# Moving twelve v sums ahead of the third tile's u, and four ahead of the sample's u, in an expert-gather schedule

**Profiler page.** How to read it: one execution, slowest core, us unless ns; L and a number is a source line. 1 busy time by engine, 2 the same in 40 slices (tenths; PEclk the granted TensorE clock), 3 DMA queues, 4 the chain that set the end, 5 groups by cost and what they waited for, 6 DMA issues and landing times. The chain is left out here.

```text
span 2959.4 us, 31624 instructions
## 1 busy us (share of the span) xinstructions
PE 2109.2 (71%) x10991; PEld 1337.8 (45%) x10991; DVE 1506.6 (51%) x3747; ACT 602.4 (20%) x1707; POOL 1486.9 (50%) x1509
## 2 busy tenths in 40 slices
PE   7999988985977777977779974764346776655044
PEld 6778864764655555653345552332133443111011
DVE  4421024046788986335741256868765666005820
ACT  4331036012323120014531111321011110000000
POOL 1210000025235567556644568777756777555775
PEclk9899989987988989987989986885668997777577
DMA  5223453435653889898979959999989999999998
GB/s 178 89 72 128 134 193 117 164 126 189 210 191 114 286 330 412 330 368 319 329 272 370 387 178 342 399 355 330 408 289 398 384 411 373 388 392 354 351 410 327
DMA packets 209781, 843.33 MB, mean 285 GB/s; under 512 B 25752, under 2 KB 32728, under 8 KB 190104
## 3 DMA queue, kind: packets, MB, share of 16 engines
q0 software_dynamic: 170912, 644.95, 58.0%
q1 hardware_dynamic: 38712, 196.36, 18.1%
HBM read 821.80 MB, written 23.54 MB: 286 GB/s over the span
## 5 line engine op out<-in xcount | busy, mean ns | idle before, releaser
L3264 POOL DMA_INDIRECT e_ring<-in_peer_u,e_idx x576 | 656.0, 1139 | 435.6 <-DVE e_dot L3412 202.1
L3412 DVE CUSTOM_DVE_ANT_0 e_ring<-e_ring,e_h 128x1024 f32<-128x1024 f32 x576 | 698.5, 1244 | 174.4 <-DMA e_ring<-in_peer_u,e_idx 130.7
L3264 POOL DMA_INDIRECT e_ring<-in_peer_v,e_idxT x576 | 616.9, 1071 | 338.6 <-issue 156.6
L3331 PE MATMUL ps<-e_ring,e_wz 128*32 128x512 f32 x2304 | 363.7, 761 | 366.0 <-DMA e_ring<-in_peer_v,e_idxT 361.8
L3331 PEld LDWEIGHTS ps<-e_ring,e_wz 128*32 128x32 f32 x2304 | 76.6, 126 | 574.4 <-issue 563.1
L360 PE MATMUL ps<-hTb,wb 128*128 128x320 f32 x384 | 113.4, 452 | 1.2 <-DMA wb<-in_weights 1.2
L1658 POOL CAST ra_atf<-ra_at 128x32 f32<-128x32 uint32 x8 | 1.7, 210 | 181.2 <-DVE ra_hit L1651 181.2
L360 PEld LDWEIGHTS ps<-hTb,wb 128*128 128x128 f32 x384 | 74.7, 199 | 31.5 <-issue 4.6
L3455 DVE TENSOR_TENSOR e_x<-e_x,ps 128x512 f32<-128x512 f32 x10 | 6.4, 684 | 153.3 <-PE ps L3331 153.2
L1057 POOL MEMSET inda<- 128x256 f32 x1 | 0.3, 311 | 159.7 <-POOLq L3703 159.7
L635 POOL TENSOR_TENSOR sa_xdt<-xnata,dt 128x512 f32<-128x512 f32 x8 | 8.3, 1042 | 118.6 <-POOLq L286 100.5
(11 more groups left out here) (729 smaller groups left out, 4334.4 us busy)
## 6 DMA issues: line engine op xcount, KB each, us to landing
wb<-in_weights SPq DMA_DIRECT2D x63, 1024.0 KB, 6.3
e_ring<-in_weights SPq DMA_DIRECT2D x36, 1024.0 KB, 4.9
wb<-in_late_weights SPq DMA_DIRECT2D x6, 2048.0 KB, 11.0
room<-in_late_weights SPq DMA_DIRECT2D x6, 2048.0 KB, 15.9
h<-in_weights SPq DMA_DIRECT2D x11, 1024.0 KB, 6.7
xs<-in_weights SPq DMA_DIRECT2D x10, 1024.0 KB, 7.7
e_ring<-in_peer_u,e_idx POOLq DMA_INDIRECT x576, 7.3
e_ring<-in_peer_v,e_idxT POOLq DMA_INDIRECT x576, 9.2
```

The lines of the kernel that those rows point to most:

```text
L3264: nc.gpsimd.indirect_dma_start(out=self.ring[:, place % self.NR, :], out_offset=None, in_=k.peer_u if kind == "u" else k.peer_v, in_offset ...
L3331: last = nc.tensor.matmul(k.ps[32 * b:32 * b + 32, self.SUMS + i, :], self.wz[:, at:at + 32], self.ring[:, self.v_at[n] % self.NR, 512 * i ...
L3412: v.tensor_tensor_reduce(uu, uu, self.h[:, tile % 2, :], 1.0, 0.0, ALU.mult, ALU.add, self.dot[:, tile % 2, t:t + 1]).then_inc(self.dotted, 1)
```

**Timings so far.**

- median of three runs: 2954.24 us
- profiled execution, its own time: 2961.13 us
- its span in the trace: 2959.4 us
- busy: TensorE matmul, VectorE, ScalarE, GpSimd: 2109.2, 1506.6, 602.4, 1486.9 us
- gathers of u, of v: 576, 576
- DMA: moved, mean: 843.33 MB, 285 GB/s
- share of 16 DMA engines' span: gather queue, hardware queue: 58.0%, 18.1%

**Computes.**

```python
def _peer(h, peer_wq, peer_sub_keys, peer_u, peer_v):
    ...
    best_s, best_pos = lax.top_k(cand_s, PEER_TOPK)
    experts = jnp.take_along_axis(cand_i, best_pos, axis=-1)
    g = jax.nn.softmax(best_s, axis=-1)
    act = jax.nn.gelu(jnp.einsum('nd,nhkd->nhk', h, peer_u[experts]).astype(jnp.float32))
    return jnp.einsum('nhk,nhkd->nd', (g * act).astype(peer_v.dtype), peer_v[experts])
```

**Change tried.** The constants `LEAD` = 12 and `TAIL` = 4 are new. Of the last 64 v of tile 1, 12 now come before tile 2's first u; the other 52 alternate in fours with tile 2's first 52 u, where before all 64 alternated with its u 28 to 91. Tile 2's u 52 to 127 then follow without any v between them, where before u 0 to 27 and u 92 to 127 stood alone. The first u of tile 2 moves from place 448 to place 460. At the end, 104 v of tile 3 instead of 100 precede the sample's u, so the sample's first u moves from place 996 to place 1000. The shares of the stages stay.

```diff
-        LAG, LATE = 28, 64
+        LAG, LATE, LEAD, TAIL = 28, 64, 12, 4
         u(0, 0, P)
         u(1, 0, LAG)
         both(1, LAG, P, 0, 0)
         v(0, P - LAG, P)
-        v(1, 0, P - LATE)
-        u(2, 0, LAG)
-        both(2, LAG, min(P, LAG + LATE), 1, P - LATE)
-        u(2, min(P, LAG + LATE), P)
-        v(1, P - max(0, LAG + LATE - P), P)
+        v(1, 0, P - LATE + LEAD)
+        both(2, 0, LATE - LEAD, 1, P - LATE + LEAD)
+        u(2, LATE - LEAD, P)
         u(3, 0, LAG)
         both(3, LAG, P, 2, 0)
         v(2, P - LAG, P)
-        v(3, 0, P - LAG)
+        v(3, 0, P - LAG + TAIL)
         u(S, 0, NS)
-        v(3, P - LAG, P)
+        v(3, P - LAG + TAIL, P)
         v(S, 0, NS)
```

**Effect.** Slower: a run takes 0.56% more time than it did.

The changed kernel takes 2973.49 us (median of 22 runs, 2956.48 to 2984.45), the kernel before 2957.38 us (median of 22 runs beside it, 2940.31 to 2963.55): ratio 1.0056, 95% interval 1.0040 to 1.0072, about 16 us slower. The profiled executions have spans of 2959.4 and 2965.2 us; the one of after came to the sample's state stage 6.7 us earlier, a lead that it already had before any place in which the orders differ (the 448th gather was issued at 1721.67 us instead of 1729.87), so the two traces are compared stage by stage.

What follows compares the result with a forecast made beforehand. DMA was taken to bound the state stage, with VectorE and DMA both near their limit in mix. Mix +38, state -16 and second limit -5 gave 17 us slower, 2971, set to 2969 us, range 2946 to 2986 us.

Steps and rivals of the forecast that it cites:

- the sum: Whole kernel: 38 - 16 - 5 = 17 us slower, 2971 us, set to 2969 us for a possible further gain in state.
- What sets the time in the mix stage: Mix stage: 20 more dots and 6 ranking steps give VectorE 43 us more, so the stage grows by 38 us.
- the 5 of the sum: Mix stage: slack absorbs about 5 us of the 43 us of work added to VectorE.
- the two gains of the sum: State stage 16 us shorter by twelve v gathers moved ahead; 5 us less at the second limit by four.
- The first hole: Before tile 2's first u: twelve v gathers fill a stretch without gathers, making the DMA-bound state stage 16 us shorter.
- The level of the DMA bound: State stage: DMA engines bound it at share 1.03 and 411 GB/s, so a 0.52 MB gather takes about 1.3 us.
- The second hole: At the second limit, before the sample's u: four gathers fit into GpSimd's 13.26 us idle time, 5 us less.
- The other side: Mix stage: VectorE's extra work mostly hides behind waits, mix grows at most 5 us, 2938 us; chance of faster 0.22.

**Why the prediction was right, point by point.**

The forecast was 2969 us, slower; measured were 2973.5 us (2957.4 before). The mechanism held: VectorE's extra work in the mix stage, 37.6 us of time, outweighs what the filled holes give back. That the total came within 5 us is in part luck, since state gave back 4 us more than forecast and the stage behind mix cost 5.7 us that the sum didn't have. The terms came out as follows, from the stages of the two profiles.

- **What sets the time in the mix stage.** The forecast: the 46 places of mix get 42 dots instead of 22 and two heads more of tile 3's ranking, 43 us more on VectorE, which lengthens the stage by 38 us. Measured: VectorE's busy time there rose from 65.5 to 105.2 us and the stage from 81.2 to 118.8 us, 37.6 more, so that 2 us were absorbed and not the 5 of the sum. This is the main cause of the slowdown. It is shown by undoing it: with both groups of v left ahead of the limits, but 40 dots first and the rest alternating with the v, so that mix held its 22 dots again, mix took 81.5 us and the kernel 2936.2 us, faster than before at a ratio of 0.9934 (0.9914 to 0.9954), some 20 us where the two gains of the sum, 16 and 5 us, add up to 21. It is shown by doing it alone too: the new alternation without any v ahead of the limits made mix 110.3 us and the kernel 1.0071 (1.0048 to 1.0094).
- **Dots and ranking both pay.** With the changed order and only the ranking back at its old places, VectorE had 88.0 us in mix, the stage took 100.3 us, and the kernel 2949.0 us, ratio 0.9982. So of the 37.6 us some 19 are the twenty dots (100.3 - 81.2) and some 18.5 the ranking (118.8 - 100.3); on VectorE the dots were 22.5 us and the six ranking steps 17.2, where the sum had 24 and 19. With the order before and only the ranking at its new places, mix grew by 14.2 us, but the kernel by less than that, at a ratio of 1.0023 (1.0003 to 1.0044); why it paid only part is open. In all six kernels mix is VectorE's busy time and 8 to 16 us more: 65.5 and 81.2, 105.2 and 118.8, 65.1 and 81.5, 102.2 and 110.3, 88.0 and 100.3, 82.4 and 95.4. TensorE's granted clock in mix fell too, from a mean of 0.61 to one of 0.51, close to the lower of its two levels (1.2 of 2.4 GHz), but it doesn't set the time: with 0.52 and the ranking back at its old places the stage was 18.5 us shorter.
- **The first hole.** The forecast: twelve gathers of 1.3 us go into a stretch in which the DMA engines idle, and state is 16 us shorter, since DMA bounds it. With the old contents of mix, state took 197.3 us against 213.4: 16.1 us, as forecast. The new alternation alone took 8.0 us off state (205.4 us), both together 22.0 (191.4 us). The forecast gave this second part only 2 us: "there DMA sets the time, so nothing comes back" was too strong. State's DMA share was 0.97 over the whole stage, but the dots that stood there without v between them seem to have held it up a little: in the kernel before, VectorE was busy 24.1 of 25 us from 1850 to 1875 us. The ranking was not what held it up: with the changed order and all of the ranking's old places state took 189.0 us, and with the order before and the ranking at its new places 210.4. The way in which the alternation shortens state is not shown.
- **The level of the DMA bound.** The sum took 411 GB/s from the row at a share of 1.03 as the full rate. The Trainium skill, page "DMA: Bandwidth & Descriptors", section "Where 436 GB/s comes from", puts the ports' ceiling at 435 GB/s and says that for transfers between HBM and SBUF the core's HBM limit of about 358 binds, although it calls a measured 425 near the ports' rate. This trace agrees with the ceiling, and 358 was no bound in it: single stretches of 25 us ran at 404 to 421 GB/s, and the measurement decides.
- **The second hole.** The forecast: four gathers, 5 us. GpSimd's idle time at the limit fell from 13.3 to 8.9 us, and was 9.2 and 7.5 us in the two other kernels with the four v ahead, 12.7 and 13.7 in the two without. The stretch from the sample query's first product to the end took 333.7 to 336.0 us with them and 334.3, 342.5 and 344.6 us without. The 5 us fit, but one kernel without them was as fast, and they were not run alone: the filled wait is shown, its price only likely.
- **What was missed.** The stage behind mix (sbs) took 70.0 us instead of 64.3. Its window before and after:

```profile
2067.40:2131.70 64.30, 22.50 (x80) 7.60 (x80) 49.32 (x94) 5.08 (x11) 49.26 (x46) 0.63 1.01 398
2076.30:2146.30 70.00, 21.50 (x80) 7.55 (x80) 48.46 (x91) 5.08 (x11) 46.60 (x48) 0.62 0.99 382
```

  It took 68.7 to 70.0 us in the three kernels with 20 or 16 dots more in mix and 63.6 to 64.3 in the three with 22 dots, wherever the ranking stood. The same three issued 45 gathers in mix and 35 in sbs, the other three 48 in mix and 32 or 33 in sbs. So two or three gathers slipped behind mix into a stage with a DMA share of 0.99, which at 1.3 us each would be 3 to 4 us; no run isolates this, and the rest is open. The 405 us behind it, compression and the sample's attention, were 3 us shorter in the profile of after, which is less than stretches with the same order differ by.
- **The other side.** The strongest way to a faster kernel was that VectorE's extra work hides behind waits on other engines, so that mix grows by 5 us at most. It did not: of 39.7 us added, 37.6 came out as time, and TensorE's wait for the stage's own product behind VectorE's queue rose from 3.0 to 56.4 us between 1990 and 2060 us.

By stages the profile of after is 12.5 us longer from state on: -22.0 in state, +37.6 in mix, +5.7 in sbs, -2.3 up to the sample query's first product, -6.5 from there to the end. The medians say 16.

**What to carry to other kernels.**

When work for one queue (here gathers, bound by DMA) is moved into a hole, look at what the move does to the other engines' share of each stage behind it: this change won 22 us in one stage, 16 of them by the filled hole, and lost 38 in the next, because the work that alternated with the moved one now came in a block with a heavy use of VectorE. Keep the mix of the tight stage as it is, and put the difference into the stage with room: the same twelve and four v, with the old contents of mix, gave 0.9934 of the time before, 2936.2 us. Steps that are tied to the places of other work (here the ranking to the dots) move with it, and have to be counted in the price.

**What the runs showed of the hardware.**

Two of VectorE's shortest operations ended together with a long one of GpSimd, and took about 20 times as long as elsewhere. Timeline of the kernel before (start, length, instruction):

```profile
1994.35 3.98 DVE L2797 CAST atf<-at 128x32 f32<-128x32 uint32 x1
1994.65 3.63 POOL L1992 TENSOR_TENSOR sm_dx<-xs,dskip_row 64x2048 f32<-64x2048 f32 x1
```

and of the kernel after:

```profile
1965.98 3.62 POOL L1992 TENSOR_TENSOR sm_dx<-xs,dskip_row 64x2048 f32<-64x2048 f32 x1
1967.03 2.60 DVE L3459 TENSOR_TENSOR e_mean<-e_ss 128x1 f32<-128x1 f32 x1
```

The cast has a median of 178 ns from 1700 to 2100 us and took 3.98 us here; the addition of one column took 0.16 us in the kernel before and 2.60 us here. Both end within 0.1 us of GpSimd's multiplication, the cast although it began 0.3 us ahead of it. The Trainium skill, page "SBUF — State Buffer", section "SBUF: two separate sides", says that VectorE and GpSimd share a pair of ports, which the one that starts first holds for its whole instruction, VectorE when it has two inputs in SBUF or works in a two-port mode. The addition, with its two inputs in SBUF, agrees. The cast doesn't fit as it stands, since its record starts first; which mode it was in, and when it asked for the ports, no row here shows.

The same program varied by more than the change did: the kernel before took 2940.3 to 2963.6 us in the 22 runs beside the change. In single profiles, one stretch of some 340 us differed by 8 us between two kernels with the same order in it, and the way to the state stage by 14.3 us between two kernels that do the same up to there.
